# Expert stage of a mixture-of-experts layer: slot table by matrix products, expert rows added into token rows by the transfer, last stage on resident tiles

**Profile.** The page is one execution under the profiler, slowest core; times in us unless marked ns, Lnnn a source line. Parts: engine busy times, 40 slices in busy tenths (PEclk is TensorE's granted clock), DMA queues, the critical chain, the costliest instruction groups (busy, mean ns, idle before and its releaser), DMA issues. The chain is left out here.

```text
span 1785.7 us, 22068 instructions
## 1 busy us (share of the span) xinstructions
PE 1479.9 (83%) x6212; PEld 1011.9 (57%) x6212; DVE 1105.0 (62%) x1678; ACT 794.6 (44%) x1195; POOL 394.5 (22%) x324
## 2 busy tenths in 40 slices
PE   7898899699999999999889949981089999999810
PEld 1675577244555555555545527871078888888600
DVE  0748762325666666698998844554254366789636
ACT  0455631203555555577767731110243245678422
POOL 0321220102222222233323212322210000000036
PEclk9999899898999999999999979895599999999955
DMA  7311111852000000010010013430545358899455
GB/s 301 117 60 43 58 51 34 314 194 64 14 14 14 11 4 13 14 28 14 14 27 0 1 54 118 165 142 24 192 162 200 153 202 335 311 380 413 156 217 194
DMA packets 95134, 215.17 MB, mean 120 GB/s; under 512 B 48864, under 2 KB 51808, under 8 KB 82912
## 3 DMA queue, kind: packets, MB, share of 16 engines
q1 hardware_dynamic: 87856, 189.74, 29.3%
q0 software_dynamic: 6128, 20.46, 3.2%
q10 hardware_dynamic: 1088, 4.19, 0.6%
HBM read 176.21 MB, written 38.17 MB: 120 GB/s over the span
## 5 line engine op out<-in xcount | busy, mean ns | idle before, releaser
L760 ACT ACTIVATE pH<-pT 128x512 fp32r<-128x512 f32 x320 | 201.5, 630 | 163.6 <-PE ps L999 158.2
L816 DVE TENSOR_REDUCE MX<-ps 128x1 f32<-128x512 f32 (+1 forms) x384 | 213.6, 598 | 70.7 <-PE ps L956 70.4
L754 ACT ACTIVATE pT<-ps 128x512 f32<-128x512 f32 x320 | 188.1, 588 | 98.8 <-PE ps L983 58.0
L605 DVE TENSOR_TENSOR pL<-pT,pH 128x512 fp32r<-128x512 f32 x240 | 169.7, 708 | 54.6 <-ACT pH L760 52.9
L605 POOL TENSOR_TENSOR pL<-pT,pH 128x512 fp32r<-128x512 f32 x80 | 106.1, 1326 | 307.1 <-ACT pH L760 307.1
L953 PE MATMUL ps<-K,Q 128*128 128x512 f32 (+3 forms) x384 | 149.2, 427 | 3.0
L999 PE MATMUL ps<-pL,Vh 128*65 128x512 f32 x320 | 132.8, 415 | 22.8 <-DVE pL L605 16.5
L1406 DVE TENSOR_TENSOR wlo<-wraw,whi 128x1024 fp32r<-128x1024 f32 x112 | 133.6, 1226 | 26.8 <-ACT whi L1491 21.2
L1624 PE MATMUL ps<-whi,xTh 128*128 128x512 f32 x352 | 140.9, 400 | 4.7 <-DVE xTl L1555 4.7
L1624 PE MATMUL ps<-wlo,xTh 128*128 128x512 f32 x352 | 138.7, 394 | 0.0
L1624 PE MATMUL ps<-whi,xTl 128*128 128x512 f32 x352 | 138.4, 393 | 0.0
(11 more groups left out here) (267 smaller groups left out, 2927.3 us busy)
## 6 DMA issues: line engine op xcount, KB each, us to landing
wraw<-in_wexp SPq DMA_DIRECT2D x84, 1024.0 KB, 7.7
ring<-in_ada_w SPq DMA_DIRECT2D x16, 1024.0 KB, 5.0
y_dram<-ys SPq DMA_DIRECT2D x22, 512.0 KB, 7.3
wraw<-in_w_in SPq DMA_DIRECT2D x32, 256.0 KB, 3.9
y_dram<-zeros SPq DMA_DIRECT2D x16, 512.0 KB, 5.4
adar<-in_ada_w SPq DMA_DIRECT2D x2, 3072.0 KB, 18.1
xraw<-in_xT SPq DMA_DIRECT2D x4, 1280.0 KB, 20.8
kr<-k_dram SPq DMA_DIRECT2D x16, 320.0 KB, 3.5
```

What stands on the lines that cost most here:

```text
L605: eng.tensor_tensor(pL[:, u % 2, :], pT[:, u % 2, :], pH[:, u % 2, :].bitcast(F32), ALU.subtract).then_inc(a2[name], 1)
L754: act.activation(pT[:, u % 2, :], ps[:, u % 2, :], ACT.Exp, scale=kind.scale).then_inc(a2["exp_d"], 1)
L760: act.activation(pH[:, u % 2, :], pT[:, u % 2, :], ACT.Copy).then_inc(a2["phi_d"], 1)
L816: dve.tensor_reduce(MX3[:, j, b:b + 1], ps[:, 4 + b, 0:n], AX.X, ALU.max, negate=True).then_inc(a2["max_red"], 1)
```

**Timings so far.**

- measured, median of 3 runs: 1786.09 us (1784.34 to 1789.55)
- the profiled execution's own time: 1787.58 us
- its span, first to last instruction: 1785.7 us
- TensorE (PE) busy: 1479.9 us, 83%
- VectorE (DVE) busy: 1105.0 us, 62%
- ScalarE (ACT) busy: 794.6 us, 44%
- GpSimd (POOL) busy: 394.5 us, 22%
- mean granted TensorE clock: 0.912
- DMA queue q1 (SyncE's): packets, MB: 87856, 189.74
- DMA queue q0 (GpSimd's): packets, MB: 6128, 20.46

**Reference program.**

```python
def moe_ffn(h, router_w, router_b, w_gate, w_up, w_down):      # 1024 tokens x 1024, 16 experts, top 2
    experts, gates = route(h, router_w, router_b)
    flat_e, flat_g = experts.reshape(n_assign), gates.reshape(n_assign)
    flat_tok = jnp.repeat(jnp.arange(t, dtype=jnp.int32), TOP_K)
    order = jnp.argsort(flat_e)
    ...
    dest = pstart[sorted_e] + jnp.arange(n_assign, dtype=jnp.int32) - start[sorted_e]
    ...
    row_tok = jnp.zeros((n_rows,), jnp.int32).at[dest].set(flat_tok[order])
    row_gate = jnp.zeros((n_rows,), h.dtype).at[dest].set(flat_g[order].astype(h.dtype))
    xs = h[row_tok].reshape(n_blk, MOE_BLOCK, d)               # blocks of 128 rows, one expert each
    def expert_block(args):
        xb, e = args
        return (jax.nn.silu(xb @ w_gate[e]) * (xb @ w_up[e])) @ w_down[e]
    ys = lax.map(expert_block, (xs, blk_expert)).reshape(n_rows, d)
    return jnp.zeros_like(h).at[row_tok].add(ys * row_gate[:, None])

# in reference(): attention and LRU mixer first, then
        x = layer_norm(DEEPNORM_ALPHA * x + g1 * y_l, ln1_g[li], ln1_b[li])
        h_l = x * (1.0 + sc2) + sh2
        ...
            f_l = moe_ffn(h_l.reshape(bsz * s, d), router_w, router_b, ...)
        ...
        x = layer_norm(DEEPNORM_ALPHA * x + g2 * f_l, ln2_g[li], ln2_b[li])
```

**Change tried.** The 16 scatters of token numbers go, and so does `rows_dram`. VectorE makes 0/1 tables instead: for each assignment, at which of 128 positions (`at_pos`) and in which block (`at_blk`) it stands. TensorE sums the products of `at_pos` with the block table times token number, and with the block table times gate. The results, `slot_tok` and `slot_gate`, stay in SBUF; an empty slot gets a row of its own behind the 1024 tokens, for which `x1_dram` and `h_dram` are 128 rows longer. The zeros that were written to `y_dram` are gone with it. In the expert stage VectorE multiplies a block by its gates as it evicts it, and GpSimd adds the 128 rows of 4 KB into `x1_dram` with one indirect transfer that adds, after the next gather of its program; SyncE stores no block. The last stage loads all eight tiles of the sum, then the gain and shift rows, and normalizes tile by tile, with VectorE's steps of three tiles overlapped.

```diff
-            pool.wait_ge(a3["z_out"], 16)
-            pool.wait_ge(a3["dest_d"], 1)
-            pool.wait_ge(a3["z_in"], 2)
-            for t in range(ST):
-                for c in range(2):
-                    pool.indirect_dma_start(rows_dram, bass.IndirectOffsetOnAxis(ap=dest[:, c, t:t + 1], axis=0), tokid[:, t:t + 1], None)\
-                        .then_inc(a3["scat"], 16)
-            pool.wait_ge(a3["scat"], 16 * 2 * ST)
...
+            ch.link(dve.tensor_copy(dest[:, :, :], rsm[:, 5:7, :]))
+            dve.tensor_scalar(dpos[:, :, :], dest[:, :, :], P - 1, None, ALU.bitwise_and)
+            ch.link(dve.tensor_scalar(dblk[:, :, :], dest[:, :, :], 7, None, ALU.arith_shift_right))
+            ch.link(dve.tensor_tensor(at_blk[:, :, :], dblk[:, :, :].rearrange("p c t -> p (c t)").unsqueeze(2).broadcast_to([P, 2 * ST, NSB]),
+                                      slotc[:, P:P + NSB].unsqueeze(1).broadcast_to([P, 2 * ST, NSB]), ALU.is_equal))
+            for c in range(2):
+                dve.tensor_tensor(blk_tok[:, c * ST:(c + 1) * ST, :], at_blk[:, c * ST:(c + 1) * ST, :],
+                                  slotc[:, P + NSB:P + NSB + ST].unsqueeze(2).broadcast_to([P, ST, NSB]), ALU.mult).then_inc(a3["tokb_d"], 1)
+            for q in range(4):
+                rows = slice(4 * q, 4 * q + 4)
+                dve.tensor_tensor(at_pos[:, rows, :], dpos[:, :, :].rearrange("p c t -> p (c t)")[:, rows].unsqueeze(2).broadcast_to([P, 4, P]),
+                                  slotc[:, 0:P].unsqueeze(1).broadcast_to([P, 4, P]), ALU.is_equal).then_inc(a3["pos_d"], 1)
             ch.link(dve.tensor_tensor(v(8), v(9), rsm[:, 5, :].unsqueeze(2).broadcast_to([P, ST, E]), ALU.is_equal))
             ch.link(dve.tensor_tensor(rt[:, 8, :], rt[:, 8, :], rt[:, 1, :], ALU.mult))
             ch.link(dve.tensor_reduce(gates[:, 0, :], v(8), AX.X, ALU.add))
             ch.link(dve.tensor_tensor(rt[:, 1, :], rt[:, 1, :], rt[:, 8, :], ALU.subtract))
             ch.link(dve.tensor_reduce(gates[:, 1, :], v(1), AX.X, ALU.add))
-            ch.link(dve.tensor_copy(dest[:, 0, :], rsm[:, 5, :]))
-            dve.tensor_copy(dest[:, 1, :], rsm[:, 6, :]).then_inc(a3["dest_d"], 1)
+            dve.tensor_tensor(blk_gate[:, :, :], at_blk[:, :, :], gates[:, :, :].rearrange("p c t -> p (c t)").unsqueeze(2).broadcast_to([P, 2 * ST, NSB]),
+                              ALU.mult).then_inc(a3["gateb_d"], 1)
+
+            dve.wait_ge(a3["slot_mm"], 1)
+            ch.link(dve.tensor_scalar(pad_tok[:, :], ps[:, 5, 0:NSB], 0.0, slotc[:, P + NSB + ST:P + NSB + ST + 1], ALU.is_equal, ALU.mult))
+            ch.link(dve.scalar_tensor_tensor(out=slot_tok[:, :], in0=ps[:, 5, 0:NSB], scalar=-1.0, in1=pad_tok[:, :], op0=ALU.add, op1=ALU.add))
+            dve.wait_ge(a3["slot_mm"], 2)
+            ch.link(dve.tensor_scalar(slot_gate[:, :], ps[:, 3, 0:NSB], 1.0 / ALPHA, None, ALU.mult))
...
+            pe.wait_ge(a3["tokb_d"], 2)
+            for i in range(2 * ST):
+                if i % 4 == 0:
+                    pe.wait_ge(a3["pos_d"], i // 4 + 1)
+                mm = pe.matmul(ps[:, 5, 0:NSB], at_pos[:, i, :], blk_tok[:, i, :], start=(i == 0), stop=(i == 2 * ST - 1))
+            mm.then_inc(a3["slot_mm"], 1)
+            pe.wait_ge(a3["gateb_d"], 1)
+            for i in range(2 * ST):
+                mm = pe.matmul(ps[:, 3, 0:NSB], at_pos[:, i, :], blk_gate[:, i, :], start=(i == 0), stop=(i == 2 * ST - 1))
+            mm.then_inc(a3["slot_mm"], 1)
         blk.close()
...
-            def store(b):
-
-                sp.wait_ge(a4["y_ev4"], b + 2)
-                sp.dma_start(y_dram[bass.ds(b * BLK, BLK), :], ys[:, :]).then_inc(a4["y_free"], 16)
-
-            sp.dma_start(row_all[:, :], rows_dram.rearrange("(b p) o -> p (b o)", p=P), allow_slow_non_contiguous=True).then_inc(a4["c4_in"], 16)
...
-            pool.wait_ge(a4["c4_in"], 32)
+            def add_rows(b):
+
+                wait_apart(pool, a4["y_ev4"], b + 2, passed)
+                pool.tensor_copy(row_ix[:, 1:2], slot_tok[:, bass.ds(b, 1)]).then_inc(a4["sx_d"], 1)
+                wait_apart(pool, a4["sx_d"], b + 2, passed)
+                pool.indirect_dma_start(x1_dram, bass.IndirectOffsetOnAxis(ap=row_ix[:, 1:2], axis=0), ys[:, :], None, compute_op=ALU.add)\
+                    .then_inc(a4["y_free"], 16)
+
+            def add_nothing():
+
+                pool.wait_ge(a4["y_ev4"], 1)
+                pool.tensor_copy(row_ix[:, 1:2], slot_tok[:, NBLK:NBLK + 1]).then_inc(a4["sx_d"], 1)
+                pool.wait_ge(a4["sx_d"], 1)
+                pool.indirect_dma_start(x1_dram, bass.IndirectOffsetOnAxis(ap=row_ix[0:16, 1:2], axis=0), ys[0:16, :], None, compute_op=ALU.add)\
+                    .then_inc(a4["y_free"], 16)
+
             gather(0)
+            add_nothing()
             wait_apart(pool, a4["turn_mm"], x_turn(0), passed)
             gather(1)
             last = last_block(pool)
...
                 with pool.If(b < last + 1):
                     wait_apart(pool, a4["turn_mm"], x_turn(b), passed)
                     gather(b + 1)
+                    add_rows(b - 1)
+            add_rows(last)
+            wait_apart(pool, a4["y_free"], last * 16 + 32, passed)
...
                 dve.wait_ge(a4["down_used"], b * FK + FK)
                 dve.wait_ge(a4["y_free"], b * 16 + 16)
-                dve.tensor_tensor(ys[:, :].rearrange("p (a b) -> p a b", a=2), ps[:, 5:7, :], g2row[:, :].rearrange("p (a b) -> p a b", a=2), ALU.mult)\
+                dve.scalar_tensor_tensor(out=ys[:, :].rearrange("p (a b) -> p a b", a=2), in0=ps[:, 5:7, :], scalar=slot_gate[:, bass.ds(b, 1)],
+                                         in1=g2row[:, :].rearrange("p (a b) -> p a b", a=2), op0=ALU.mult, op1=ALU.mult)\
...
+            for t in range(ST):
+                sp.dma_start(z5[:, t, :], x1_dram[t * P:(t + 1) * P, :]).then_inc(a5[f"z_in{t}"], 16)
             sp.dma_start(ln2[:, :, :], A["ln2"]).then_inc(a5["c5_in"], 16)
...
             for t in range(ST):
...
                 sp.wait_ge(a5["fin_d"], t + 1)
...
+                sp.dma_start(out[0, t * P:(t + 1) * P, :], r5[:, t, :]).then_inc(a5["fin_out"], 16)
+            sp.wait_ge(a5["fin_out"], 16 * ST)
 
         @block.gpsimd
         def _(pool):
...
             pool.wait_ge(a5["c5_in"], 16)
             for t in range(ST):
                 pool.wait_ge(a5["norm_d"], t + 1)
...
+                pool.tensor_tensor(r5[:, t, :], r5[:, t, :], ln2[:, 0, :], ALU.mult).then_inc(a5["gain_d"], 1)
 
         @block.scalar
         def _(act):
...
+            def norm(t):
+                act.wait_ge(a5["neg_d"], t + 1)
+                act.activation(r5[:, t, :], z5[:, t, :], ACT.Identity, bias=st5[:, t, 12:13], scale=st5[:, t, 15:16]).then_inc(a5["norm_d"], 1)
+
             for t in range(ST):
...
                 act.wait_ge(a5["var_d"], t + 1)
...
+                act.activation(st5[:, t, 14:15], st5[:, t, 13:14], ACT.Sqrt).then_inc(a5["root_d"], 1)
+                if t:
+                    norm(t - 1)
+            norm(ST - 1)
 
         @block.vector
         def _(dve):
             ch = Chain(dve, s["dve_c"], dve_links)
...
+
+            def stats(t):
+                s_ = st5[:, t, :]
+                dve.wait_ge(a5[f"z_in{t}"], 16)
+                for b in range(2):
+                    ins = dve.bn_stats(s_[:, 6 * b:6 * b + 6], z5[:, t, b * 512:(b + 1) * 512])
+                ch.link(ins)
+                ch.link(dve.bn_aggr(s_[:, 12:14], s_[:, 0:12]))
+                dve.tensor_scalar(s_[:, 13:14], s_[:, 13:14], EPS / ALPHA ** 2, None, ALU.add).then_inc(a5["var_d"], 1)
+
+            def scales(t):
+                s_ = st5[:, t, :]
+                dve.wait_ge(a5["root_d"], t + 1)
+                ch.link(dve.reciprocal(s_[:, 15:16], s_[:, 14:15]))
+                dve.tensor_scalar(s_[:, 12:13], s_[:, 12:13], s_[:, 15:16], -1.0, ALU.mult, ALU.mult).then_inc(a5["neg_d"], 1)
 
             def shift(t):
                 dve.wait_ge(a5["gain_d"], t + 1)
...
+                dve.tensor_tensor(r5[:, t, :], r5[:, t, :], ln2[:, 1, :], ALU.add).then_inc(a5["fin_d"], 1)
+
+            dve.wait_ge(a5["c5_in"], 16)
             for t in range(ST):
...
+                stats(t)
                 if t:
...
+                    scales(t - 1)
+                if t > 1:
+                    shift(t - 2)
+            scales(ST - 1)
+            shift(ST - 2)
             shift(ST - 1)
         blk.close()
```

**Forecast.** The prediction took the expert loop to be bound by TensorE at 17.7 us a block, with late gathers adding 60 us; 1786 - 43 + 60 = 1803, so it predicted 1800 us, between 1750 and 1855.

**Effect.** Change in run time: +4.6%.

The changed kernel takes 1869.08 us in the median (1862.58 to 1875.72), the kernel before 1785.73 us beside it: a ratio of 1.0463, 95% interval 1.0423 to 1.0504. It is 83 us slower.

A forecast was written before the change was run, and what follows sets the result against it.

The forecast's parts named there:

- main term: Expert loop: gathers issued behind the eviction wait and the add land late, costing 60 us.
- smaller terms: Outside the expert loop: slot table, row-list load and last stage save time, the last add costs some; 43 us gained.
- about 15 of 21 blocks load weights and pay 4 us, the others nearly nothing: 60 us: Expert loop: tile 2.2 us late, the add's 512 KB ahead in the queue some 2 us more, in weight-loading blocks.
- The block that the sum was taken from: Expert loop: gather began at 1575.1, tile wanted at 1590.5; forecast GpSimd release 1580.7, gather issue 1584.1, landing 1592.7.
- the gather comes late and the loop feeds on itself: Expert loop: a late tile delays the block's own down product and so the next gather; about 4 us a weight-loading block.
- Slot table: Between VectorE's last routing step and the next stage: 30.5 us of scatters replaced by 9 us, 21 us saved.
- Row list: Ahead of the first weights: the element-wise load of the row list goes, 3 us saved.
- Last add: The last add costs 4 us more than a store.
- Last stage: Sixteen gathers and two VectorE passes a tile go; 15 us loads, eight tiles, tail: 78.7 us becomes 55, 23 saved.

The follow-up runs named there:

- wait alone: The kernel before, plus one wait: GpSimd waits for a block's eviction before going on to a later gather; SyncE still stores the rows. 1802.64 us, ratio 1.0085.

**Why the prediction was wrong.**

The forecast was 1800 us, slower, with a range up to 1855; the kernel takes 1869.1 us against 1785.7. The direction, which the forecast gave a chance of 0.57, and the mechanism were right; the main term, 60 us for the expert loop, was half of the 117 that the loop lost. The smaller terms came to 43 us of gain and measured 39.7, and that they come so near is luck: each of the four was off, by 2 to 6 us, in both directions.

**The main cause.** GpSimd issues both the gather of the next block's rows into the single tile and the transfer that adds a finished block into DRAM, and the change put the add first. So the gather waits for the finished block's eviction and then lands behind an adding transfer; inside the loop TensorE waited 85.4 us for the tile, where it had not waited before, and was busy 28.7 us longer at a lower clock. With the gather issued first and all adds kept the kernel took 1754.5 us, 115 us less than the changed kernel and 32 less than the one before. Stage by stage of additions the expert stage reads 438.2 us before, 455.7 with the wait for the eviction alone, 505.0 with the changed kernel's whole order but plain writes, and 556.5 with adds. So about 17 us belong to the wait, 49 to the rest of the order with a plain transfer in it, and 52 to the adding.

What the order does to one block shows in the traces of the same four kernels. A round goes from one turned tile to the next; the numbers are means of 20 rounds, in us, worked out from the starts and ends in each trace:

| | tile turned to eviction's end | from there to the gather's issue | the gather's landing | tile lies ready | round |
|---|---|---|---|---|---|
| before | 9.2 | -6.9 (issued ahead of it) | 6.6 | 8.9 | 17.7 |
| wait alone | 9.4 | 2.1 | 6.0 | 1.1 | 18.6 |
| plain transfer | 10.1 | 3.5 | 7.1 | 0.3 | 21.0 |
| adding transfer | 10.5 | 4.4 | 8.4 | 0.1 | 23.4 |

With the wait alone the tile is still ready 1.1 us ahead of its use on average. From there on each step goes into the round: the copies and the issue of a plain transfer with 1.4 us, the longer issue of one that adds with 0.9 more, the gather's landing behind them with 1.1 and 1.3, and the eviction, which comes later itself, with 0.7 and 0.4.

**Step that failed: "about 15 of 21 blocks load weights and pay 4 us, the others nearly nothing: 60 us."** The loop lost 117 us (from the first turned tile to the end of the last eviction 417 us became 534). Of the last 20 rounds, 12 took 24.0 to 26.8 us instead of 17.7, on average 7.9 us more, and the other 8 on average 2.4 more. The forecast had a slow round as 7.9 us from the turned tile to the eviction's end, 3.4 to the gather's issue and 10.6 for its landing, 21.9 in all; the 12 slow ones have 10.5, 4.4 and 10.6, 25.6 in all. So:

- The eviction comes later than assumed, by 2.6 us a slow round. The block that the sum was taken from was a lenient one. There the eviction's end (1580.7) followed 4.8 us after VectorE began on the turned tile; in 13 of 21 blocks it is 6.9 to 7.9 us, as in the very next one, where VectorE splits four units of the next down weights first. In the changed kernel it is up to 9.6.
- GpSimd's two copies, two waits and the add's issue take 3.8 to 4.9 us instead of 3.4, 1.0 more on average. That a transfer which adds costs more than one that writes was not priced; together with its effect on the gather's landing it is 52 us of the stage.
- The landing was not the miss: 8.6 us and 2 more for the add is what the slow rounds have in the mean (9.0 to 12.7 us).
- "Nearly nothing" was wrong for the other blocks. Their gathers land in 4.6 to 5.7 us, but the eviction and GpSimd's steps ahead of them take 15.0 us, and that makes 20.1 instead of 17.7.
- The clock was left out. After a standstill of 8.5 us the granted clock was 0.51 for some 4 us: some products took 0.63 us and came 0.43 us apart, instead of 0.39 and 0.23. TensorE's busy time in the stage grew by 28.7 us, with a mean granted clock of 0.88 where it was 0.95. This is no term beside the others: 9 of the 22 evictions waited for TensorE's products, so part of it can be in the later eviction; how much was not measured. The Trainium skill (TensorE: Matmul & The Clock Gate, "HAM oscillation") describes the same: a kernel that waits for DMA again and again pays for the lower clock after each wait, beside the wait. This trace agrees: to each microsecond waited in the loop come 0.3 of longer work (28.7 to 85.4 us).

**Step that was right: the gather comes late and the loop feeds on itself.** The forecast had GpSimd released by the eviction and the gather issued behind the add; so it is in the trace after, in one block with the eviction's end at 1589.3, the gather's issue at 1593.1 and TensorE at a standstill from 1597.1 until the tile has landed at 1605.5. A late tile delays the down product, its eviction and so the next gather.

**Slot table: 21 us forecast, 15.3 measured.** The scatters' 30.5 us went. In their place the two chains of 32 TensorE instructions take 7.0 us each at a granted clock of 0.50, one behind the other. The forecast had 9 us for everything and let them overlap; from VectorE's last shared step (1239.0) to the stage it is 17.4 us. TensorE had been nearly idle for over 10 us ahead of them. Timeline of the kernel after:

```profile
1241.71 7.01 PE L1367 MATMUL ps<-blk_tok,xt 128*128 128x32 f32 x32 [10.18 <-DVE xt L1296]
...
1248.53 7.01 PE L1371 MATMUL ps<-blk_gate,xt 128*128 128x32 f32 x32
```

**Row list: 3 us forecast, 7 measured.** The forecast took 3 us for the load of the row list that falls away ahead of the first weights. From the stage's start to the first turned tile 17.5 us became 10.5 (1268.8 to 1286.3, 1256.3 to 1266.9).

**Last add: 4 us forecast, 8 measured.** The forecast had the last add cost 4 us more than a store. From the last eviction's end to the last stage 3.6 us became 11.6 (1703.4 to 1707.0, 1801.2 to 1812.8).

**Last stage: 23 us forecast, 25.4 measured.** All eight tiles are loaded ahead of the first pass and the sixteen gathers are gone. VectorE waits 15 us for the loads and the gain rows, as forecast, and then has 28.7 us of work in place of 45.4.

**What to carry to other kernels.**

Before a step is put into an engine's program, ask what stands behind it: an instruction that waits for a late event holds back every issue after it, here a gather into a single tile, which before the change lay ready 6 to 11 us ahead of its use. Put the issue that others wait for first: with the gather first and every add kept the kernel took 1754.5 us instead of 1869.1. Cutting each add from 128 to 16 rows won 51 us where it stood ahead of the gather and about 5 behind it. (A second tile for the gathers, the other way to win slack, was not tried.) Read the slack from the hardest blocks of a loop, not from one that is at hand, and price what TensorE's clock takes when each round gets a wait.

**What the runs showed of the hardware that was not expected.**

- An indirect transfer of 128 rows of 4 KB into DRAM that adds lands in 6.6 us in the median, against 4.1 us for one that writes the same rows plainly and 3.5 us for one that adds 16 of them, in the same order of work. With the same 6512 packets and 23.66 MB, GpSimd's queue took 5.7% of the engines' time against 3.6%. The Trainium skill (Collectives: The Full Stack, "The bandwidth ceiling") says of the reductions in collectives that they are slower because the add needs two source reads, not because adding costs time; the runs here agree that an add takes longer than a copy, and show nothing of the reads by themselves.
- Its issue takes 1.6 to 2.0 us of GpSimd in the timeline, against 1.0 to 1.35 us for the plain write of the same rows.
- The highest DMA share of all runs (0.73 in the expert stage) went with nearly the old length of that stage (442.9 us against 438.2): the queues had room for the adds.
